# Product with V in two fp32r passes, with the turned probabilities and V split in two

## The edit

V is kept as fp32r in two halves, high part and rest, side by side per key/value head (`V[.., t, kv, 2, 64]`), so that one stationary operand of 128 columns holds both. The turned probabilities are split too: ScalarE copies them as fp32r to `PT`, VectorE subtracts `PT` from PSUM into `PL`. Two fp32r matmuls (moving `PT`, then `PL`) replace the fp32 one; the upper half of the partitions of the product then belongs to V's rest. ScalarE copies it to `OL`, and VectorE adds the two halves where it copied before. ScalarE scales heads 1 and 2 of each group by the reciprocal of the sum; VectorE keeps heads 0 and 3. The heads of a group are spread over its steps by `when`. GpSimd makes V's rests (`value_lo`), and the past V is loaded, copied and split in the same way.

```diff
+BY_ACT = (1, 2)
+
+
+def when(g, n):
+
+    return max(g, 0) * n // GROUP if n >= GROUP else min(max(g, 0), n - 1)
...
-        V = at("V", [P, 10, NKV * HD], F32, r_q)
+        V = at("V", [P, 10, NKV, 2, HD], F32R, r_q)
...
+                def value_lo(n):
+                    m, t = ROWS[ORDER[n]], ORDER[n]
+                    g_.wait_ge(v_put, l * 9 + n + 1)
+                    g_.tensor_tensor(V[0:m, t, :, 1, :], SB[0:m, C_V:C_IW].rearrange("p (v c) -> p v c", v=NKV),
+                                     V[0:m, t, :, 0, :].bitcast(F32), ALU.subtract).then_inc(v_lo, 1)
...
                     if u >= 2:
-                        pe.wait_ge(pt_made, l * NU + u - 1)
+                        pe.wait_ge(pl_made, l * NU + u - 1)
                     for g in range(GROUP):
                         if kt == 0:
-                            pe.wait_ge(p_ready, (l * NGRP + i) * GROUP + g + 1)
+                            if g in BY_ACT:
+                                pe.wait_ge(p_by_act, (l * NGRP + i) * 2 + BY_ACT.index(g) + 1)
+                            else:
+                                pe.wait_ge(p_by_dve, (l * NGRP + i) * 2 + (g > 0) + 1)
                         last = nc.tensor.transpose(PS[0:w, 4 + u % 2, g * m:(g + 1) * m],
                                                    prob(PA, i, g)[0:m, dst:dst + w], cst["ident"][0:m, 0:m])
                     last.then_inc(turned_p, 1)
...
-                    pe.wait_ge(pt_made, l * NU + u + 1)
+                    pe.wait_ge(pl_made, l * NU + u + 1)
                     if kt == 0 and a > 0:
                         pe.wait_ge(o_made, (l * NGRP + NKV * (a - 1) + kv + 1) * 2)
-                    nc.tensor.matmul(PS[:, 6 + kv, 0:GROUP * m], V[0:w, vt, :],
-                                            PT[0:w, u % 3, 0:GROUP * m],
-                                     start=(kt == 0), stop=(kt == len(key_tiles(t)) - 1))\
-                        .then_inc(pv_done, 1)
+                    both = V[0:w, vt, kv, :, :].rearrange("p h c -> p (h c)")
+                    for x, p in enumerate((PT[0:w, u % 3, :], PL[u % 3][0:w, :])):
+                        last = nc.tensor.matmul(PS[:, 6 + kv, 0:GROUP * m], both, p[:, 0:GROUP * m],
+                                                start=(kt == 0 and x == 0),
+                                                stop=(x == 1 and kt == len(key_tiles(t)) - 1))
+                    last.then_inc(pv_done, 1)
...
-                        if j == i + 2 and min(max(g, 0), n - 1) == kt:
+                        if j == i + 2 and when(g, n) == kt:
                             logits(j, g)
                     if u + 1 < NU:
                         turn_p(u + 1)
...
-                        act.wait_ge(v_put, nn)
+                        act.wait_ge(v_lo, nn)
...
+                def scale_row(i, g):
+                    t, c = ORDER[i // NKV], i % 3 * GROUP + g
+                    m, row = ROWS[t], prob(PA, i, g)[0:ROWS[t], 0:EXT[t]]
+                    act.wait_ge(rden_made, (l * NGRP + i) * GROUP + g + 1)
+                    nc.scalar.activation(row, row, ACT.Copy, scale=RDEN[0:m, c:c + 1]).then_inc(p_by_act, 1)
+
+                def rows(i, g):
+                    exponent(i, g)
+                    if g - 1 in BY_ACT:
+                        scale_row(i, g - 1)
+
+                def low_outputs(i):
+                    a, kv = divmod(i, NKV)
+                    m = ROWS[ORDER[a]]
+                    act.wait_ge(pv_done, l * NU + ENDS[i])
+                    if i:
+                        act.wait_ge(o_made, (l * NGRP + i) * 2)
+                    copy(OL[0:HD, 0:GROUP * m], PS[HD:P, 6 + kv, 0:GROUP * m]).then_inc(ol_made, 1)
+
                 for g in range(GROUP):
-                    exponent(0, g)
-                i = 0
+                    rows(0, g)
                 for u, (a, kv, kt) in enumerate(STEPS):
                     t, now = ORDER[a], NKV * a + kv
                     m, w, n = ROWS[t], key_tiles(t)[kt][2], len(key_tiles(t))
@@ -1263,14 +1313,15 @@
                         act.wait_ge(pv_done, l * NU + u - 2)
                     copy(PT[0:w, u % 3, 0:GROUP * m], PS[0:w, 4 + u % 2, 0:GROUP * m]).then_inc(pt_made, 1)
                     for g in range(GROUP):
-                        if now + 1 < NGRP and min(g, n - 1) == kt:
-                            exponent(now + 1, g)
-                    if i + 1 < len(ENDS) and u == ENDS[i + 1] + 1:
-                        o_hi_copy(i)
-                        i += 1
-                while i < 18:
-                    o_hi_copy(i)
-                    i += 1
+                        if now + 1 < NGRP and when(g, n) == kt:
+                            rows(now + 1, g)
+                    if now > 1 and kt == 0:
+                        o_hi_copy(now - 2)
+                    if now and kt == 0:
+                        low_outputs(now - 1)
+                low_outputs(NGRP - 1)
+                o_hi_copy(NGRP - 2)
+                o_hi_copy(NGRP - 1)
...
-                    dve.wait_ge(rden_made, n)
-                    V_.tensor_scalar(row_, row_, RDEN[0:m, c:c + 1], None, ALU.mult).then_inc(p_ready, 1)
+                    if g not in BY_ACT:
+                        dve.wait_ge(rden_made, n)
+                        V_.tensor_scalar(row_, row_, RDEN[0:m, c:c + 1], None, ALU.mult).then_inc(p_by_dve, 1)
+
+                def low_half(u):
+                    a, kv, kt = STEPS[u]
+                    m, w = ROWS[ORDER[a]], key_tiles(ORDER[a])[kt][2]
+                    dve.wait_ge(pt_made, l * NU + u + 1)
+                    V_.tensor_tensor(PL[u % 3][0:w, 0:GROUP * m], PS[0:w, 4 + u % 2, 0:GROUP * m],
+                                     PT[0:w, u % 3, 0:GROUP * m].bitcast(F32), ALU.subtract).then_inc(pl_made, 1)
 
                 def outputs(i):
                     a, kv = divmod(i, NKV)
                     m = ROWS[ORDER[a]]
-                    dve.wait_ge(pv_done, l * NU + ENDS[i])
+                    dve.wait_ge(ol_made, l * NGRP + i + 1)
                     if i > 1:
                         dve.wait_ge(o_lo, l * 18 + i - 1)
                     for odd in range(2):
-                        o = PS[kv * HD:(kv + 1) * HD, 6 + kv, 0:GROUP * m].rearrange("p (g o m) -> p g o m", o=2, m=m)
-                        V_.tensor_copy(O2[odd * HD:(odd + 1) * HD, i % 2, :, 0:m], o[:, :, odd, :])\
-                            .then_inc(o_made, 1)
+                        hi, lo = (x.rearrange("p (g o m) -> p g o m", o=2, m=m)[:, :, odd, :]
+                                  for x in (PS[0:HD, 6 + kv, 0:GROUP * m], OL[0:HD, 0:GROUP * m]))
+                        V_.tensor_tensor(O2[odd * HD:(odd + 1) * HD, i % 2, :, 0:m], hi, lo, ALU.add).then_inc(o_made, 1)
...
-                for i in range(NGRP + 1):
+                for u, (a, kv, kt) in enumerate(STEPS):
+                    i, n = NKV * a + kv, len(key_tiles(ORDER[a]))
                     for g in range(-1, GROUP):
+                        if when(g, n) != kt:
+                            continue
                         if (i + 2, g) in ROW_NO:
                             mask_row(i + 2, g)
                         if g == 0 and i:
@@ -1913,6 +1977,9 @@
                             o_lo_part(i - 2)
                         if g >= 0 and i + 1 < NGRP:
                             normalise(i + 1, g)
+                    low_half(u)
+                outputs(NGRP - 1)
+                o_lo_part(NGRP - 2)
```

More of the change, by code:

```diff
@@ L209, in area @@
             assert 2 * CW * 4 <= 2880 and 8192 * (KT - 1) + ROW + 2880 + 6 * PIECE * 4 <= 2 * KT * QC * 4
-            assert 16 * NKEY + 12288 + 2 * GROUP * LONG * 4 + 2048 <= 2 * half
+            assert 16 * NKEY + 12288 + 2 * GROUP * LONG * 4 + 4096 <= 2 * KT * QC * 4
             return (put("WQ", [P, KT, 2, QC], F32R, ra),
@@ L228, in area @@
                     put("O2", [P, 2, 2, P], F32, rk + 12288 + 2 * GROUP * LONG * 4),
+                    put("OL", [P, GROUP * P], F32, rk + 12288 + 2 * GROUP * LONG * 4 + 2048),
                     put("WD", [P, KT - 1, 2, KT, P], F32R, rh),
@@ L263, in build @@
         RANK = at("RANK", [P, EXT[7]], F32, r_q + 10 * 256 * 4)
-        PT = at("PT", [P, 3, 512], F32, r_q + 10 * 256 * 4)
+        PT = at("PT", [P, 3, 512], F32R, r_q + 10 * 256 * 4)
+        PL = [at("PL%d" % i, [P, 512], F32R, o) for i, o in enumerate((r_e, r_e + 2048, r_q + 10 * 256 * 4 + 6144))]
+        assert 6144 + 2048 <= 2 * NKEY * 4 and 4096 <= QC * 4
         r_f = r_q + 10 * NKV * HD * 4
         SQE = at("SQE", [P, 2, CW], F32, r_f)
-        DND = at("DND", [P, 3, PIECE], F32, r_f + 2880)
+        VP = at("VP", [P, NKV * HD], F32, r_q + 4 * NKV * HD * 4 + 3 * PAST * 4)
         S0 = at("S0", [P, CW], F32, r_q + 10 * 256 * 4 + 2048)
         S3 = [at("S3%d" % i, [P, CW], F32, r_q + 10 * 256 * 4 + i * NKEY * 4) for i in range(2)]
-        assert 2880 + 3 * PIECE * 4 <= 10 * (256 - NKV * HD) * 4
```

(39 more changed lines are left out.)

## The computation

```python
logits = jnp.einsum('bqhgd,bqkhd->bqhgk', q, kg) * (HEAD_DIM ** -0.5)
logits = jnp.where(valid[:, :, None, None, :], logits, -jnp.inf)
p = jax.nn.softmax(logits, axis=-1)
o = jnp.einsum('bqhgk,bqkhd->bqhgd', p, vg)
```

## Where the time went without the edit

| What | before |
|---|---|
| time, median of 3 | 3,482.98 us |
| the profiled execution: time / span | 3,480.94 us / 3,479.2 us |
| PE busy | 3,326.1 us (96%) |
| PE weight load busy | 3,162.6 us (91%) |
| DVE busy | 1,880.0 us (54%) |
| ACT busy | 769.8 us (22%) |
| POOL busy | 1,123.4 us (32%) |
| chain that ended last, PE's share | 89% |
| of it the product with V, L825 | 5% |
| of it the logits, L796 | 3% |
| of it the transposes, L813 | 2% |

### Its profile

How to read it: one execution, slowest core, us unless ns; L and a number is a source line. 1 busy time by engine, 2 the same in 40 slices (tenths; PEclk the granted TensorE clock), 3 DMA queues, 4 the chain that set the end, 5 groups by cost and what they waited for, 6 DMA issues and landing times.

```text
span 3479.2 us, 49293 instructions
## 1 busy us (share of the span) xinstructions
PE 3326.1 (96%) x19604; PEld 3162.6 (91%) x19604; DVE 1880.0 (54%) x3093; ACT 769.8 (22%) x1368; POOL 1123.4 (32%) x517
## 2 busy tenths in 40 slices
PE   4999999999999999999969999989999999999997
PEld 3989997669999999999969999966799999999997
DVE  5259997645563242415562699956455624233255
ACT  4330112550330010101233201136413201001011
POOL 2023332004543343434420233310153433443360
PEclk8999998999999999999989999989999999999998
DMA  3111223003321111111331112220133111111113
GB/s 125 50 67 42 70 91 112 25 26 118 106 76 49 43 43 48 42 42 47 106 98 56 62 44 86 87 98 19 62 106 115 54 47 44 43 43 48 42 61 102
DMA packets 96798, 230.00 MB, mean 66 GB/s; under 512 B 11952, under 2 KB 53520, under 8 KB 96656
## 3 DMA queue, kind: packets, MB, share of 16 engines
q1 hardware_dynamic: 33552, 122.57, 11.2%
q10 hardware_dynamic: 63104, 105.48, 8.7%
HBM read 176.37 MB, written 51.65 MB: 66 GB/s over the span
## 4 chain that ended last, share of the span: by engine, by line
PE 89%; DVE 5%; ACT 2%; issue 1%; DMA 1%; ACTq 1%; POOL 1%; DVEq 0%; POOLq 0%
PE PS L536 60%; PE PS L545 9%; PE PS L638 6%; PE PS L825 5%; PE PS L796 3%; PE PS L813 2%; PE PS L668 1%; PE PS L706 1%; PE PS L652 1%; DVE X L1576 1%; DVE HN L1531 1%; DVE X L1582 1%; DMA HN<-x_keep 1%; ACT SB L999 1%; DVE H L1527 1%
## 5 line engine op out<-in xcount | busy, mean ns | idle before, releaser
L536 PE MATMUL PS<-H,W 128*128 128x358 f32 x8064 | 1331.2, 327 | 0.0
L536 PEld LDWEIGHTS PS<-H,W 128*128 128x128 f32 x8064 | 1329.0, 189 | 0.0
L418 POOL TENSOR_TENSOR W<-RAW,ones 128x1024 fp32r<-128x1024 f32 x184 | 358.4, 1948 | 1699.4 <-PE PS L536 1650.5
L536 PE MATMUL PS<-A,W 128*128 128x358 f32 x4608 | 760.9, 327 | 0.0
L536 PEld LDWEIGHTS PS<-A,W 128*128 128x128 f32 x4608 | 759.5, 189 | 1.5 <-issue 1.5
L420 POOL TENSOR_TENSOR W<-RAW,W 128x1024 fp32r<-128x1024 f32 x184 | 510.0, 2772 | 14.4
L1802 DVE TENSOR_SCALAR_CACHE_REDUCE PASS<-SC,TC,CST 128x400 bf16<-128x400 f32 x372 | 356.1, 1019 | 1.7
L638 PE MATMUL PS<-WQ,H 128*128 128x364 f32 (+1 forms) x1296 | 243.9, 345 | 45.6 <-ACT SB L999 38.5
L638 PEld LDWEIGHTS PS<-WQ,H 128*128 128x128 f32 (+1 forms) x1296 | 217.9, 189 | 57.8 <-ACT SB L999 41.4
L1966 DVE TENSOR_TENSOR SQ<-SQ,RS 128x1074 f32<-128x1074 f32 x64 | 117.7, 1840 | 265.1 <-ACT SQ L1376 258.8
L1376 ACT ACTIVATE SQ<-PS 128x1074 f32<-128x1074 f32 x64 | 68.4, 1068 | 811.3 <-PE PS L536 808.4
(11 more groups left out here) (180 smaller groups left out, 2957.4 us busy)
## 6 DMA issues: line engine op xcount, KB each, us to landing
RAW<-in_w_slab SPq DMA_DIRECT2D x216, 512.0 KB, 3.6
gates<-GS ACTq DMA_DIRECT2D x32, 537.0 KB, 2.9
x_keep<-X ACTq DMA_DIRECT2D x9, 1432.0 KB, 7.4
RAW<-in_w_qkv SPq DMA_DIRECT2D x16, 546.0 KB, 3.6
GA<-gates ACTq DMA_DIRECT2D x16, 537.0 KB, 3.6
GB<-gates ACTq DMA_DIRECT2D x16, 537.0 KB, 4.6
ALO<-x_keep ACTq DMA_DIRECT2D x6, 1432.0 KB, 7.5
qs_keep<-QH ACTq DMA_DIRECT2D x16, 512.0 KB, 2.6
```

Source lines behind the costliest of these rows:

```text
L418: g_.tensor_tensor(hi, raw, one, ALU.mult).then_inc(hi_split, 1)
L536: mm = nc.tensor.matmul(PS[:, b0 + c, 0:CW], W[:, s, w, k, :], act[:, a, k, c * CW:(c + 1) * CW], start=(first and w == 0 and a == 0), sto ...
```

## Expected

VectorE and TensorE waiting in series were to bound the attention stage: 164 busy + 80 idle + about 20 is 264 us against 194, +140 over both layers, so 3,622 us (3,560 to 3,700, 8 chances in 10).

## Timing with the edit

New time over old: 1.0763, so slower.

The changed kernel takes 3,749.16 us (median of 4 runs, 3,744.01 to 3,753.76) against 3,482.55 us: 1.0763 times the time before, 95% interval 1.0750 to 1.0777. The profiled execution has a span of 3,751.9 us; before it was 3,479.2 us.

A forecast was written before the change was run, and what follows sets the result against it.

The forecast's parts named there:

- TensorE sets the end of this stage: Attention stage, 568 to 762 us in the first layer: TensorE's rows follow one another almost without idle.
- two fp32r passes save it about 36 us per layer: Product with V: two passes of 0.23 us replace 0.86, saving 0.40 in each of 88 wide steps of a layer.
- VectorE's work alone would fit: Attention stage: VectorE, busy 126 us of 192, loses 18 of normalising and gains 56 of subtractions: 164 busy.
- The subtraction: VectorE's rest of the turned probabilities: 512 columns some 0.61 us each, 92 per layer, 56 us in all.
- The order ties the logits behind the product and the rest behind the mask: Attention steps: VectorE masks before its rest; TensorE's logits follow the previous product, which waits for the previous step's rest.
- VectorE stands idle for 1.25 us for each of 64 heads, 80 us per layer: Attention stage: VectorE waits through product (0.46 us), logits (0.49 on average) and handovers (0.3) for each head.
- the forecast's rate: Logits in the attention stage: two passes of 0.23 us per 512 columns, 0.49 us on average per head.
- the forecast's terms: VectorE's wait per head in the attention stage: product 0.46 us, logits by their columns, handovers 0.3.
- The hand-over: Handovers between TensorE and VectorE in the attention stage, estimated at 0.3 us for each head.
- The stage takes 264 us, against 194 before: Attention stage per layer: 164 busy, 80 idle and about 20 more make 264 us, +70 per layer, +140 in all.
- the rest instead of 20: Attention stage: about 20 us for its start and for the last two groups, which have no masks left.
- ScalarE and GpSimd cost little: ScalarE keeps slack with two scalings per group added; GpSimd's nine small subtractions in the projection cost little.

## Afterwards

### Why the prediction was right in its direction and too small

The change made the kernel slower, 3,482.55 to 3,749.16 us, because it ties TensorE and VectorE into a ring. VectorE makes the rest of a step's turned probabilities behind that step's masks; the product of the step waits for the rest; the logits of the next step stand behind the product in TensorE's order; and the next mask waits for them. With the rest made ahead of the masks, and all work kept, the kernel took 3,507.39 us: the place of one instruction carries 241.8 of the 266.6 us. Part of that is TensorE's clock, which fell to a mean of 0.63 in the first stage (0.92 before), because TensorE kept waiting in the ring; with that one call moved it was 0.87. With only transposes added, where TensorE waited, it was 0.91, and 88.2 us came back.

- **TensorE sets the end of this stage, and two fp32r passes save it about 36 us per layer.** The first half is right for the kernel before: 195 us busy of 205. The price of the two passes was right where matmuls follow one another: with the rests of the probabilities left out, a product took 0.46 us there, against 0.86 before. The saving was still too high. In that kernel the stages shrank by 17.0 and 16.2 us, about half; TensorE's idle time in the first rose from 9.6 to 16.3 us, its clock fell from 0.92 to 0.87, and a product that started behind a wait took 0.73 us.
- **VectorE's work alone would fit.** Right, and on the safe side. The forecast had 164 us busy in a stage, the trace 151. The subtraction came to 0.66 us on average against 0.61 forecast. The sum over the groups before (126 us) had counted overlapping instructions twice: the busy time of the whole stage is 114.
- **The order ties the logits behind the product and the rest behind the mask.** Right. The chain of waits shows product, logits, mask, reciprocal, rest and product again with no overlap, 4.75 us for one of these steps. Moving the rest ahead of the masks or the logits ahead of the product gave back 241.8 and 179.6 us.
- **VectorE stands idle for 1.25 us for each of 64 heads, 80 us per layer.** This is the term that was mis-sized. The trace has 159.2 us of such waits in the first layer, in 66 waits of 2.4 us. The forecast had taken the product at 0.46 us and the logits at 0.49 on average from rows at the full clock of 2.4 GHz, in which the matmuls follow one another. Both were longer in the ring, for two reasons. The larger is the clock. In the changed kernel TensorE waited in each turn, and the granted clock was 0.50 between 580 and 680 us, where no single wait of TensorE was longer than 1.9 us, and 0.63 over the stage. Before, the clock fell at the start of this stage too (0.58 from 568 to 580 us), but it was back at 1.00 from 640 us. So for much of it TensorE ran at 1.2 GHz: one pass of 512 columns took 0.42 instead of 0.23 us, the product 1.22 and the logits 1.60 us in the ring. The smaller reason shows at the full clock, in the run with more transposes: a product that started behind a wait took 0.73 us and not 0.46, and the logits of 784 columns 0.94 us, where the forecast's rate gives 0.70. For a mask of 656 columns the forecast's terms give 1.35 us (0.46 + 0.59 + 0.3); VectorE waited 1.68 us at a clock of 1.00 and 2.90 at 0.50. So 1.22 of the missing 1.55 us are the clock's there, and 0.33 would have been missing at the full clock too. The hand-over was over-estimated: it shows as 0.02 to 0.04 us a piece in the chain of waits, and not as 0.3 in all.
- **The stage takes 264 us, against 194 before.** It took 337 us. The terms are 151 busy instead of 164, 159 of waits for logits instead of 80, and 27 of the rest instead of 20: the whole miss is in the waits. The base was misread too: the last product of the first stage before starts at 772.3 us and not at 762, so the stage had 204 us and not 194. Measured from the true base, the forecast stage of 264 us would have meant 60 us more per layer and not 70; it took 133 more.
- **3,622 us, 3,560 to 3,700.** This sum priced the ring at the full clock; the fall of the clock was left out of it, and the upper bound of 3,700 us did not cover it. With the transposes made four times over in the steps with logits, which raised the clock of the first stage to 0.91, the kernel took 3,660.99 us, 88.2 us less than without them. That is within 39 us of the forecast, partly by luck: from the true base of 204 us the same stages would have given about 3,603 us, so at the higher clock the ring still cost some 58 us more than it was priced at.
- **ScalarE and GpSimd cost little.** Right. ScalarE was busy for 146 of 339 us. The first stage began 3.8 us later, and that bounds the cost of GpSimd's subtractions and of the other changes in the projection.

The Trainium skill says in "TensorE: Matmul & The Clock Gate", Part 1, that the array's clock is gated by recent activity, and gives starts 426.7 ns apart for back-to-back matmuls of 512 columns when cold and 215.7 ns when warm. This case's trace agrees at the low clock, 0.42 us in the changed kernel in a stretch with a mean granted clock of 0.50, and comes near at the high one, 0.23 us before at 1.00. Its section "HAM oscillation — how this bites in real kernels" describes a product that goes cold since it waits for a transfer in each tile; here the waits were for another engine, the longest for the rest 3.1 us, and the run with more transposes shows that the clock depends on what TensorE does in them: 0.63 without and 0.91 with.

What stays open: of the 24 us over the kernel before that remain with the rest ahead of the masks, no run separates VectorE's work from the turns of two steps and from the clock of 0.87. The share of the low clock is known only as at least 88 us, since the added transposes may cost something themselves.

### What to carry to other kernels

When an engine that was off the path gets a piece inside the loop, write down both engines' orders and look for a cycle: the new piece's place within the step matters more than its length (0.66 us here). Put what the critical engine waits for ahead of what only the next iterations need. Price TensorE's parts of such a chain from their start behind a wait to their end, and at the clock that it will have while it waits, not from the dense rows of the kernel before: a product of 0.46 us there took 0.73 us behind a wait at the full clock and 1.22 us at the low one.

### What the runs showed of the hardware

More work made the kernel faster: 1,296 added transposes, where TensorE mostly waited, raised the mean granted clock of the first attention stage from 0.63 to 0.91 and cut 88.2 us from 3,749.16 us.

Short waits were enough to hold the clock down. It fell at the start of the first attention stage in both kernels. Before the change it was back at 1.00 from 640 us; after it, it stayed at 0.50 from 580 to 680 us, with no wait of TensorE longer than 1.9 us in that stretch.

Two fp32r passes of 512 columns took 0.46 us directly behind other matmuls and 0.73 us, from start to end, behind a wait.
